# Neighbourhood attention: the copy of the turned outputs moves from ScalarE to VectorE

**Trace summary.** How to read it: one execution, slowest core, us unless ns; L and a number is a source line. 1 busy time by engine, 2 the same in 40 slices (tenths; PEclk the granted TensorE clock), 3 DMA queues, 4 the chain that set the end, 5 groups by cost and what they waited for, 6 DMA issues and landing times.

```text
span 1144.3 us, 18479 instructions; the slowest of 8 cores (1140.6 to 1144.3 us)
## 1 busy us (share of the span) xinstructions
PE 1082.0 (95%) x5745; PEld 530.3 (46%) x5854; DVE 580.2 (51%) x1005; ACT 544.2 (48%) x980; POOL 39.6 (3%) x56
## 2 busy tenths in 40 slices
PE   3898988989798999999999999999999999999998
PEld 1354456666443544444444444444444444444443
DVE  3567957776555644444444465435251616070707
ACT  3788778888688422222222245342425151606060
POOL 0000000000122000000000000000000000000000
PEclk9999999999998999999999999999999999999999
DMA  9935521341290571112220640040404040404007
GB/s 290 231 137 194 177 73 34 60 96 33 61 226 10 127 132 31 21 24 37 38 38 0 197 98 1 1 74 1 74 1 74 1 74 1 75 0 74 1 1 294
DMA packets 28140, 89.01 MB, mean 78 GB/s; under 512 B 2576, under 2 KB 14992, under 8 KB 21648
## 3 DMA queue, kind: packets, MB, share of 16 engines
q0 software_dynamic: 7072, 36.96, 18.3%
q1 hardware_dynamic: 20976, 50.86, 13.8%
HBM read 110.10 MB, written 12.58 MB: 107 GB/s over the span
## 4 chain that ended last, share of the span: by engine, by line
PE 82%; ACT 6%; issue 5%; DVE 4%; DMA 3%; ACTq 0%; SPq 0%; POOL 0%; DVEq 0%; POOLq 0%
PE ps L725 19%; PE ps L737 19%; PE ps L661 14%; PE ps L675 5%; PE ps L702 5%; PE ps L494 4%; DMA arena<-w_qkv 3%; PE ps L512 2%; PE ps L672 2%; PE ps L474 2%; PE ps L525 2%; DVE arena L944 1%; PE ps L467 1%; PE ps L542 1%; ACT arena L846 1%
## 5 line engine op out<-in xcount | busy, mean ns | idle before, releaser
L1138 DVE TENSOR_TENSOR arena<-ps,arena 128x512 f32<-128x512 f32 x256 | 176.9, 692 | 255.7 <-PE ps L737 220.6
L725 PE MATMUL ps<-arena 128*128 128x512 bf16 x1004 | 221.6, 379 | 1.1
L737 PE MATMUL ps<-arena 128*128 128x512 bf16 x1003 | 221.2, 379 | 1.1
L917 ACT ACTIVATE arena<-ps 128x512 f32<-128x512 f32 x128 | 76.3, 596 | 242.5 <-PE ps L725 241.8
L661 PE MATMUL ps<-arena 128*128 128x512 bf16 x752 | 179.9, 379 | 0.8
L725 PEld LDWEIGHTS ps<-arena 128*128 128x128 bf16 x1024 | 100.4, 98 | 120.7
L737 PEld LDWEIGHTS ps<-arena 128*128 128x128 bf16 x1024 | 100.0, 98 | 121.0
L883 ACT ACTIVATE arena<-ps,vec 128x512 f32<-128x512 f32 x96 | 66.0, 687 | 179.5 <-PE ps L661 179.5
L1103 DVE TENSOR_TENSOR arena<-arena,ps 128x512 f32<-128x512 f32 x96 | 66.0, 688 | 130.8 <-PE ps L675 94.0
L661 PEld LDWEIGHTS ps<-arena 128*128 128x128 bf16 x768 | 75.1, 98 | 90.4
L828 ACT ACTIVATE arena<-ps 128x512 bf16<-128x512 f32 (+1 forms) x184 | 86.1, 554 | 7.3 <-PE ps L512 6.9
(11 more groups left out here) (110 smaller groups left out, 960.2 us busy)
## 6 DMA issues: line engine op xcount, KB each, us to landing
arena<-xT SPq DMA_DIRECT2D x23, 1024.0 KB, 7.3
arena<-w_ff POOLq DMA_DIRECT2D x16, 1024.0 KB, 12.7
arena<-w_gate POOLq DMA_DIRECT2D x8, 1024.0 KB, 9.8
y<-arena SPq DMA_DIRECT2D x15, 512.0 KB, 2.7
arena<-w_qkv SPq DMA_DIRECT2D x6, 1024.0 KB, 14.4
xscratch<-arena SPq DMA_DIRECT2D x64, 64.0 KB, 2.0
arena<-xscratch SPq DMA_DIRECT2D x2, 2048.0 KB, 21.7
arena<-nabias POOLq DMA_DIRECT2D x4, 832.0 KB, 7.9
```

The lines of the kernel that those rows point to most:

```text
L725: ins = e.matmul(ff_bank(g)[:], lhsT=w1s[s][:, k, fc * 128:(fc + 1) * 128], rhs=h2T[:, k, tb * 512:(tb + 1) * 512], start=(k == 0), stop=( ...
L737: ins = e.matmul(ff_bank(g)[:], lhsT=w2s[s][:, fc, d * 128:(d + 1) * 128], rhs=aTs[s][:, fc, tb * 512:(tb + 1) * 512], start=(fc == 0), st ...
L917: e.activation(out=t, in_=ff_bank(48 * grp + i)[:], func=AF.Relu).then_inc(a_rl, 1)
L1138: e.tensor_tensor(out=x1[tb][:, d, :], in0=ff_bank(g)[:], in1=x1[tb][:, d, :], op=ALU.add).then_inc(v_f2, 1)
```

**Old kernel.**

| what | value |
|---|---|
| time, median of 3 runs | 1146.79 us (1145.9 to 1147.89) |
| the profiled execution's own time | 1145.79 us |
| span of its slowest core (core 2) | 1144.3 us |
| all cores' spans | 1140.6 to 1144.3 us |
| granted TensorE clock, by core | 0.991 to 0.997 |
| busy over the span: PE, DVE, ACT, POOL | 1082.0, 580.2, 544.2, 39.6 us |
| busy in 204 to 240 us (inside the stage): PE, DVE, ACT | 32.42, 24.96, 31.00 us of 36 |

**Computes.**

```python
h = rmsnorm(x, norm1_g)
z = h @ w_in
qa = rmsnorm(na_q.reshape(B, S, NA_HEADS, NA_HEAD_DIM), na_q_g)
ka = rmsnorm(na_k.reshape(B, S, NA_HEADS, NA_HEAD_DIM), na_k_g)
va = na_v.reshape(B, S, NA_HEADS, NA_HEAD_DIM)
# in neighbourhood_attention_2d:
s = jnp.einsum('brchd,brwkhd->bhrcwk', qg, kb) * scale
s = jnp.where(col_valid[:, None, :], s + bias[None], NEG_INF)
p = jax.nn.softmax(s, axis=(-2, -1))
o = jnp.einsum('bhrcwk,brwkhd->brchd', p, vb)
# then y_na = o @ w_na_o; y_f (Fourier mixing), y_mem (memory attention),
# three gates, w_out, and the feed-forward with w_ff1, w_ff2
```

**Change tried.** The copy of the turned outputs of tile s-4 leaves the head of ScalarE's slot s and becomes a `tensor_copy` at the head of VectorE's slot s. VectorE's loop gets one more slot for it, and the semaphore that frees the output banks is now VectorE's. Data, shapes, buffers and PE's program are the same.

```diff
@@ tensor engine
                 e.wait_ge(v_pm, n + 1)
                 if n >= 2:
-                    e.wait_ge(a_ot, n - 1)
+                    e.wait_ge(v_ot, n - 1)
                 for hh in range(2):
@@
             e.wait_ge(a_e, SB[64])
-            e.wait_ge(a_ot, 64)
+            e.wait_ge(v_ot, 64)
             e.wait_ge(a_x, 32)
@@ scalar engine
             for s in range(68):
-                if s >= 4:
-                    n = s - 4
-                    hp, tl, par = n // 16, n % 16, n % 2
-                    e.wait_ge(p_ot, n + 1)
-                    e.activation(out=oT[:, hp, tl * 128:(tl + 1) * 128], in_=psb[OUT_BANKS[par]][:, 512:640], func=AF.Copy).then_inc(a_ot, 1)
                 if s < 64:
@@ vector engine
-            for s in range(67):
+            for s in range(68):
+                if s >= 4:
+                    n = s - 4
+                    hp, tl, par = n // 16, n % 16, n % 2
+                    e.wait_ge(p_ot, n + 1)
+                    e.tensor_copy(out=oT[:, hp, tl * 128:(tl + 1) * 128], in_=psb[OUT_BANKS[par]][:, 512:640]).then_inc(v_ot, 1)
                 if s % 2 == 0 and s // 2 < 32:
                     i = s // 2
                     e.wait_ge(p_u, i + 1)
                     if i >= 2:
                         e.wait_ge(p_x, i - 1)
                     e.tensor_copy(out=Ur[i % 2], in_=ps[5 + i % 2][:]).then_inc(v_u, 1)
-                if s >= 3:
+                if 3 <= s < 67:
                     n = s - 3
```

More of the change, by code:

```diff
@@ L245, in build @@
         p_s, a_e, v_pm, p_o = sem("p_s"), sem("a_e"), sem("v_pm"), sem("p_o")
-        v_r, v_on, p_ot, a_ot = sem("v_r"), sem("v_on"), sem("p_ot"), sem("a_ot")
+        v_r, v_on, p_ot, v_ot = sem("v_r"), sem("v_on"), sem("p_ot"), sem("v_ot")
         p_u, v_u, p_x, a_x = sem("p_u"), sem("v_u"), sem("p_x"), sem("a_x")
```

**Predicted.** It took the loop of PE and ScalarE in the 64 attention steps as the bound. 12.5 us for 22 pairs, plus 1.4 for short bands, minus 1 for bias exponentials, made about +13 us: 1159.5 us, between 1154 and 1163.5.

**After the run.** Change in run time: +0.61%.

| | before | after |
|---|---|---|
| time, median | 1146.42 us (1145.9 to 1147.89) | 1153.05 us (1152.41 to 1153.27) |
| ratio | 1 | 1.0061, 95% interval 1.0047 to 1.0075 |
| span of the slowest core of the profiled execution | 1144.3 us | 1150.9 us |
| first to last out matmul (L525), all eight cores | 142.3 to 142.7 us | 147.5 to 147.9 us |
| last out matmul to first gate matmul, median of the cores | 75.6 us | 78.5 us |

The kernel became slower, by 6.6 us. The 13 us that were forecast are twice that, and the measured time lies just under the range. The stage itself is 5.2 us longer in the median of the cores and 4.8 to 5.6 us on each. What lies around the stage differs from core to core and from run to run, and is taken up at the end.

What follows compares the result with a forecast made beforehand.

Steps and rivals of the forecast that it cites:

- The late bank: Neighbourhood attention, even steps: VectorE's copy, in order behind the mask multiply, frees the output bank late; out matmuls start 0.57 us later.
- the loop of 4.97 us: Two attention steps: scores, exponentials, mask multiply and copy were to close a loop of 4.97 us in place of 4.39.
- the ring of PE and the copy: Neighbourhood attention before the change: PE, busy nearly all the time, and ScalarE form one loop, 4.39 us for two steps.
- the term of 22 pairs: Some 22 of the 32 pairs of attention steps were to pay for the late copy: 12.5 us in all.
- the prediction's path: Attention, even steps: mask multiply, then VectorE's copy, then out matmuls, starting near 225.52 in place of 224.93, 0.57 us later.
- The copy's own price: Head copy on VectorE: to cost what its product over 128 columns out of PSUM costs, 0.29 us.
- The slots with the bias exponentials: 12 steps where ScalarE sets the pace: the change gives back 0.16 us each, at most 1.9 us, counted as 1.
- the four pairs of slots with short bands: Four pairs of attention steps with shorter bands: an estimated loss of 0.35 us each, 1.4 us together.

**Why the prediction had the sign right and the size twice too large.**

**The late bank was there.** The prediction said that the copy, in order behind VectorE's mask multiply, would free the output bank late, that only even slots would show it, and that nothing behind the stage would give it back. The idle time in front of the out matmuls rose from 10.2 to 20.5 us, nearly all of it for VectorE's copy. In the plain slots of the last pair of heads they waited 0.59 to 0.61 us in the even slots and not at all in the odd ones. In the first three pairs, in the slots just behind the queries' copies, the wait was 0.14 to 0.38 us in the even slots and up to 0.31 us in an odd one. The stage, from the first to the last out matmul, grew from 142.3 to 142.7 us by core to 147.5 to 147.9 us, by 5.2 us in the median.

**The step that failed is the loop of 4.97 us.** The prediction took the ring of PE and the copy (scores, exponentials, copy, out matmuls) for what sets the 4.39 us of two slots. So it took the whole delay of the even-slot out matmuls, 0.57 us, as a lengthening of the loop: it left all the time from those matmuls to the next odd slot's scores as it was. Before the change that stretch took 1.75 us (220.53 to 222.28); after it, 1.46 us (226.46 to 227.92). Most of the 0.29 us was another wait of PE, the turn's for VectorE's division. PE cannot lose the same time twice: a stall ahead of the out matmuls first eats up the stall that would have come at the turn. The delay itself, from the odd slot's scores to the out matmuls, was 0.47 us (2.65 before, 3.12 after), and 0.47 - 0.29 leaves 0.18 to 0.19 us for two slots: 4.58 in place of 4.39 us. With 0.19 in place of 0.57 the term of 22 pairs is 4.2 us in place of 12.5. Measured on the slowest core, those 22 pairs lost 5.2 us, since the queries' copies lie in some of them.

**Before the change VectorE's own loop set the pace of plain slots, and the copy made that loop longer: this is the main cause.** The loop is the mask multiply, VectorE's copy of a Fourier input block, the reciprocal, the division, PE's turn, the scores, the exponentials, and the mask multiply two slots on. With a third output bank, taken from the scores, so that no copy is waited for, the kernel with the copy on ScalarE kept its 4.38 us for two slots, with PE waiting 0.35 us at the turn for the division. The scores hid nothing by it: they waited 0.3 us in the whole stage. The same kernel with the copy on VectorE took 4.52 us, and its wait at the turn was 0.49 us. The copy keeps VectorE 0.13 to 0.14 us between the mask multiply and the division, and that is what the two slots grew by. Over the stage it is 142.5 - 139.7 = 2.8 us.

**With two banks the late bank adds 2.4 us to that.** In plain slots of the changed kernel it is just ahead of VectorE's loop, 4.58 us against 4.52: PE comes to the turn late and no longer waits there for the division. So the prediction's path was real after the change, but it sets a period 0.06 us longer than VectorE's loop alone, not 0.57. In the second pair of heads the late bank added 0.64 us in the four slots with the queries' copies (0.92 us more than with the copy on ScalarE, against 0.28 us with three banks), 0.14 us in the short bands and about 0.03 us in four plain slots, and it took 0.50 us off where ScalarE makes the bias exponentials, since there it had been ScalarE's copy that came late. The other three pairs of heads added 0.3 to 0.5 us each, and the first slots and the end of the stage about 0.4 us each. Together 2.8 and 2.4 are the 5.2 us by which the stage grew, of 6.6 us of the kernel.

**Moving the copy ahead of the mask multiply did not help.** The bank was then free in time (1.3 us of idle time before the out matmuls in the whole stage), but the stage took 150.1 us, 2.4 more than with the copy at the slot's head, and the kernel 1154.31 us: there the copy waits for PE's turn, and the mask multiply stands behind it. Neither place in VectorE's queue made the copy free.

The Trainium skill, PSUM — Partial Sum Buffer, section Engine vs sequencer instructions, says that the queues of ScalarE and VectorE are strictly first in, first out. The trace of the changed kernel agrees: the copy whose input had been turned by 229.92 started at 230.68, behind the mask multiply that began at 229.93.

**The copy's own price.** It was put at 0.29 us, from the division over 128 columns, which reads 32-bit values. It measured 0.218 us on average, about 0.07 us less, and it started 0.08 us before the recorded end of the mask multiply. From the start of the mask multiply to the out matmuls the changed kernel took 1.11 us (229.93 to 231.04) where the prediction had 1.23 (224.29 to 225.52). That brings the delay from 0.57 to 0.47 us. (The prediction's sum is off by 0.02 too: 225.12 + 0.29 is 225.41 and not 225.38, and 225.52 lies 0.59 behind 224.93. It changes nothing.)

The Trainium skill, Perfetto Trace Analysis, section Optimizing Scalar/DVE Operations, says of the fixed data-access overhead of an instruction of VectorE or ScalarE that its profiled latency is about twice the time for which it keeps the engine busy, since the half that acknowledges the write overlaps with the next instruction. The trace of the changed kernel shows such an overlap: 0.09 us for the copy (0.22 long, the next one starts after 0.13) and 0.08 us for the mask multiply (0.83 and 0.75). It is about the same for a short instruction as for a long one. For a loop that is bound by the engine's queue it is the time to the next start that counts.

**Terms that were missed or right by luck.** The copies of the next queries (1.40 us on VectorE, in three slots) were not in the sum. There the out matmuls waited up to 1.30 us, and four slots took 0.82 to 0.94 us more, where four plain ones took 0.3 to 0.4 (once 0.65). With these copies put behind the head copy the stage was 1.6 us shorter on the core where the clock did not fall. The slots with the bias exponentials gave back 0.22, 0.57 and 0.57 us in the three pairs of heads, 1.4 us in all; the prediction counted 1, from the time that the copy had occupied ScalarE. With three banks, where no bank is waited for, the same move gave back only 0.12 and 0.07 us in the first two pairs and cost 0.1 us in the third, so that most of the 1.4 us was the bank's wait and the number was near by luck. The 1.4 us for the four pairs of slots with short bands, an estimate without a derivation, met 1.35 us.

**The rest, 1.4 us of the kernel's 6.6, is not explained by the stage.** In the two profiled executions core 2 was the slowest both times. There the stage began 3.3 us later after the change (166.8 and 170.1 us) and took 5.2 us more, the stretch from the last out matmul to the first gate matmul took 2.3 us less (78.7 and 76.4 us), and what follows 0.4 us more: 6.6 us in all. So the 1.4 us is a balance of larger parts, and these vary with the core: on the other seven the stage began at 164.9 to 167.5 us in both kernels. Ahead of the late start the granted clock of that core had been at half twice, with a mean of 0.79 in 56 to 64 us and of 0.83 in 160 to 170 us. That this made it late is not shown: three cores with 0.83 in 160 to 170 us, but without the earlier fall, began the stage at 166.8 to 167.3 us.

Behind the stage the clock falls in two places. Right after it, it was at half for about 3.4 us on seven cores and 6.8 us on one before the change, and for 6.8 us on six and 3.4 us on two after it. In the memory attention it fell to half on two of eight cores before, for 6.8 us, and on seven of eight after, for 6.8 us on six and 3.4 us on one. Two windows of core 0, of the kernel before and of the changed one (from:to, length, busy us of PE, PEld, DVE, ACT and POOL, granted clock, DMA share, GB/s):

```profile
360.00:366.00 6.00, 2.75 (x10) 0.86 (x11) 3.06 (x5) 5.68 (x11) 0.12 (x1) 1.00 0.01 3
366.00:372.00 6.00, 4.77 (x21) 1.74 (x20) 3.92 (x7) 3.67 (x7) 0.00 (x0) 1.00 0.01 3
```

```profile
366.00:372.00 6.00, 2.56 (x9) 0.73 (x9) 3.40 (x5) 5.63 (x12) 0.50 (x1) 0.94 0.01 3
372.00:378.00 6.00, 5.82 (x14) 2.05 (x15) 2.10 (x5) 2.83 (x5) 0.00 (x0) 0.50 0.01 3
```

The same stretch of work, with PE busy 2.75 and 2.56 of 6 us, was followed by the full clock of 2.4 GHz in one kernel and by 1.2 GHz in the other. From the last out matmul to the first gate matmul the cores took 75.1 to 75.7 us with 3.4 us at the half clock and 78.0 to 78.9 us with 13.6 us, so that each further 3.4 us at half clock cost some 1 us. Why the clock fell on more cores is open: the kernel with the copy ahead of the mask multiply has a still longer stage and took only 75.3 to 76.7 us in the same place, which is why its time hardly differs from the changed kernel's. No run was made for it.

**What to carry to other kernels.**

An engine with 30% idle time can still set the pace: follow the loop of waits once round, by the start of one instruction to its next start two slots on, through every engine's queue, before some work is moved to the engine that seems free. When one wait of an in-order engine grows, look for the next wait behind it in the same loop, since a new stall first swallows the old one; only the difference between the two is lost. To learn which of two nearly equal loops binds, take one wait away with another buffer and see whether the period changes. Here it stayed at 4.38 us with a third output bank, so the bank did not bind; that the loop through VectorE did was shown by the copy, which lengthened the period by just the 0.14 us for which it keeps that engine.

**What was not expected of the hardware.**

- A 128-column bf16 copy out of PSUM took 0.218 us on VectorE and 0.296 us on ScalarE, yet it kept either engine for only 0.13 to 0.16 us (from the copy's start to the next one's: VectorE 225.25 to 225.39, ScalarE 229.71 to 229.87).
- A third output bank, taken from the scores, shortened the stage by 2.8 us (142.5 to 139.7) with the copy on ScalarE and by 5.2 us (147.7 to 142.5) with the copy on VectorE, although the scores then had three banks in place of four; with the copy on ScalarE the kernel took 0.9965 of its time before (0.9951 to 0.9979). The scores' wait for a bank was 0.3 us in the whole stage.
- The granted clock fell to half behind the same lull of PE on some cores and not on others (PE busy 2.75 us of 6 with the full clock behind it, 2.56 us of 6 with the half one). 13.6 us at half clock in place of 3.4 in the stretch behind the stage went with 78.0 to 78.9 us in place of 75.1 to 75.7.
